# One layer of a hybrid decoder: the first norm and the q, k, v projection merged into one stage of units by token slab, and the output projection in 17 tiles of 128 rows

### What is the reference?

```python
def _block(x, ...):                       # x: rows x 1024
    h = rmsnorm(x, norm_mix)
    (qa, ka, va, za, ba, aa, qb, kb, vb, rb, lrb, gate_a, gate_b) = jnp.split(h @ w_in, idx, axis=-1)
    qkv_a, conv_a_new = causal_dwconv(jnp.concatenate([qa, ka, va], -1), w_conv_a, conv_a_prev)  # 4 taps
    qkv_a = jax.nn.silu(qkv_a.astype(f32))
    qa, ka, va = jnp.split(qkv_a, [HA * DKA, 2 * HA * DKA], axis=-1)    # 4 heads of 128 each
    qa = l2norm(qa.reshape(bsz, t, HA, DKA)) * (DKA ** -0.5)
    ka = l2norm(ka.reshape(bsz, t, HA, DKA))
    beta_a = jax.nn.sigmoid(ba.astype(f32))
    g_a = -jnp.exp(a_log.astype(f32)) * jax.nn.softplus(aa.astype(f32) + dt_bias.astype(f32))
    ...                                   # gated delta rule on q, k, v (o_a), gated linear attention (o_b)
    o_a = rmsnorm(o_a, onorm_a) * jax.nn.silu(za.astype(f32).reshape(bsz, t, HA, DVA))
    o_b = rmsnorm(o_b, onorm_b) * jax.nn.silu(rb.astype(f32).reshape(bsz, t, HB, DVB))
    mix = jax.nn.sigmoid(gate_a) * y_a + jax.nn.sigmoid(gate_b) * y_b
    x = x + mix @ w_o
    h = rmsnorm(x, norm_ffn)
    ...                                   # ConvFFN, final norm
def l2norm(a):
    return a * lax.rsqrt(jnp.sum(a * a, axis=-1, keepdims=True) + EPS)
```

### What was edited?

The two stages become one without a barrier between them. The unit of work is now one block of 128 channels in one slab of about 384 rows: 72 units in 36 pairs, ordered by slab (first q for the first two slabs). A unit is projected with a halo of 3 rows; ACT writes one tap from PSUM to SBUF, DVE adds the other three reading PSUM, and ACT's SiLU writes q, k or v unnormed. POOL squares q and k, and PE sums the squares as matmuls with one column for each row tile. The norm of k goes into per-row factors of the delta rule, once, for all rows; that of q goes into the eps of the output norm (`dve_oq`). Decode rows are convolved apart, on POOL. The output projection goes in 16 tiles of 128 rows and one of 32; 13 lie among the projections and 4 behind them. The removed functions stand in the listing above.

```diff
--- before.py
+++ after.py
...
+CSLABS = [(0, 400)] + [(400 + 384 * s, 384) for s in range(4)] + [(1936, 144)]
...
+        mixed = (0, 1, 8, 2, 3, 9, 4, 5, 10, 6, 7, 11)
+        units = ([(s, cc) for s in (0, 1) for cc in q4] + [(0, cc) for cc in k4]
+                 + [u for i in range(4) for u in ((1, 4 + i), (0, 8 + i))] + [(1, cc) for cc in v4]
+                 + [(s, cc) for s in (2, 3, 5) for cc in mixed] + [(4, cc) for cc in q4 + k4 + v4])
+        NP = len(units) // 2
+        qk_no = {u: i for i, u in enumerate(u for u, (s, cc) in enumerate(units) if cc < 8)}
+        tiles_of = [(0, 4), (4, 7), (7, 10), (10, 13), (13, 16), (16, 18)]
+        roots = [(0, 4), (4, 7), (7, 10), (10, 18)]
+        root_of = [0] * 4 + [1] * 3 + [2] * 3 + [3] * 8
+
+        def halo(s):
+            return 3 if s else 0
+
+        def prompt_cols(s):
+            return min(CSLABS[s][1], NPC - CSLABS[s][0])
+
...
             pool.dma_start(out=wsl[0][:, :, :], in_=w_in_blk(0, 512)).then_inc(ld_wq[0], 16)
-            pool.dma_start(out=wbg[:, :, :], in_=w_in_blk(BA, 8)).then_inc(ld_bg, 16)
-            pool.wait_ge(d_hb, 12)
+            pool_consts()
+            pool.wait_ge(x_in[6], 16)
             for g in (1, 2):
                 pool.dma_start(out=wsl[g][:, :, :], in_=w_in_blk(g * 512, 512)).then_inc(ld_wq[g], 16)
+            pool.dma_start(out=wbg[:, :, :], in_=w_in_blk(BA, 8)).then_inc(ld_bg, 16)
...
+        def pool_square(u):
+            s, cc = units[u]
+            if cc >= 8:
+                return
+            i = qk_no[u]
+            c0, n = CSLABS[s][0], prompt_cols(s)
+            x = qkv(cc, slice(c0, c0 + n))
+            pool.wait_ge(a_sv, u + 1)
+            if i >= NSQ:
+                pool.wait_ge(p_ss, i - NSQ + 1)
+            pool.tensor_tensor(out=sq[i % NSQ][:, 0:n], in0=x, in1=x, op=ALU.mult).then_inc(g_sq, 1)
+
+        def ev_on_act(ti):
+
+            return ti >= 7 or ti % 3 == 2
...
+        def pe_unit(u):
+            s, cc = units[u]
+            c0, n = CSLABS[s]
+            last = tiles_of[s][1] - 1
+            if u >= NPB:
+                pe.wait_ge(d_cv, u - NPB + 1)
+            elif u >= 3:
+                pe.wait_ge(d_pq, 2)
+            if u < 20:
+                pe.wait_ge(ld_wq[cc // 4], 16)
+            if cc % 4 == 0:
+                pe.wait_ge(a_ev, n_ev(last, True))
+                pe.wait_ge(d_ev, n_ev(last, False))
+            w = n + halo(s)
+            for kc in range(8):
+                i = mm(PB[2 + u % NPB][:, 0:w], wsl[cc // 4][:, kc, (cc % 4) * 128:(cc % 4 + 1) * 128], hT[:, kc, c0 - halo(s):c0 + n], kc == 0, kc == 7)
+            i.then_inc(p_pre, 1)
+
+        def pe_ss(u):
+            s, cc = units[u]
+            if cc >= 8:
+                return
+            i = qk_no[u]
+            pe.wait_ge(g_sq, i + 1)
+            for ti in range(tiles_of[s][0], min(tiles_of[s][1], 17)):
+                c0, n = TILES[ti]
+                r0 = c0 - CSLABS[s][0]
+                j = mm(PB[7][0:n, ti * 8 + cc:ti * 8 + cc + 1], sq[i % NSQ][:, r0:r0 + n], ones_f[:, 0:1])
+            j.then_inc(p_ss, 1)
 
...
+        def pe_front():
+            for ti in range(4):
+                pe_tr(ti)
+            pe_history()
+            for p in range(NP):
+                if p == 2:
+                    for ti in (4, 5, 6):
+                        pe_tr(ti)
+                if p == 9:
+                    pe_tr(7)
+                if p == 10:
+                    pe_tr(8)
+                    pe_tr(9)
+                if p == 14:
+                    pe_tr(10)
+                if p == 15:
+                    pe_tr(11)
+                    pe_tr(12)
+                if 16 <= p <= 20:
+                    pe_tr(p - 3)
+                if p == 24:
+                    pe_bg()
+                if p == 28:
                     pe_sums()
-                if p == 3:
-                    pe_dec_bcast()
-                if p < 4:
-                    pe_ss(2 * p)
-                    pe_ss(2 * p + 1)
-            pe.wait_ge(g_pre, 12)
-            pe.wait_ge(s_dve, 9)
-            pe.wait_ge(a_lns, 40)
-            for cc in range(12):
-                i = tr(PB[7 - cc // 4][0:19, (cc % 4) * 128:(cc % 4) * 128 + 128], newA[:, cc, :], ident_f[:, :])
-                if cc % 4 == 3:
-                    i.then_inc(p_cvo, 1)
-
-
...
+        def act_tap(u):
+            s, cc = units[u]
+            n, b = prompt_cols(s), PB[2 + u % NPB]
+            act.wait_ge(p_pre, u + 1)
+            if u >= NCV:
+                act.wait_ge(a_sv, u - NCV + 1)
+            if u == 0:
+                act.wait_ge(d_pq, 2)
+            if s == 5:
+                af(newA[:, cc, :], b[:, n:n + 19], AF.Copy).then_inc(a_new, 1)
+            af(cv[u % NCV][:, 0:n], b[:, halo(s):halo(s) + n], AF.Copy, scale=pq[:, cc, 51:52]).then_inc(a_tap, 1)
+
+        def act_silu(u):
+            s, cc = units[u]
+            c0, n = CSLABS[s][0], prompt_cols(s)
+            act.wait_ge(d_cv, u + 1)
+            af(qkv(cc, slice(c0, c0 + n)), cv[u % NCV][:, 0:n], AF.Silu).then_inc(a_sv, 1)
...
+        def act_key_roots():
+            act.wait_ge(d_ssq, 2)
+            af(rk[:, 0, :, :], ssq[:, :, 4:8], AF.Ln, bias=eps_col[:, 0:1]).then_inc(a_lnk, 1)
+            act.wait_ge(a_lnk, 1)
+            af(rk[:, 1, :, :], rk[:, 0, :, :], AF.Exp, scale=-0.5)
+            af(rk[:, 2, :, :], rk[:, 0, :, :], AF.Exp, scale=-1.0).then_inc(a_rk, 1)
...
+        def conv_tap(u, i):
+            s, cc = units[u]
+            n, b = prompt_cols(s), PB[2 + u % NPB]
+            d = 0 if s else 3 - i
+            src = b[:, i:i + n] if s else b[:, 0:n - d]
+            return stt(cv[u % NCV][:, d:n], src, pq[:, cc, 48 + i:49 + i], cv[u % NCV][:, d:n], ALU.mult, ALU.add)
+
+        def dve_conv(p):
+            u, w = 2 * p, 2 * p + 1
+            if p == 0:
                 dve.wait_ge(d_pq, 2)
-            if cc >= 2:
-                dve.wait_ge(a_sv, cc - 1)
-            ts(cv[:, 0:NPC], p[:, 0:NPC], w(0), ALU.mult)
-            ts(cv[:, DEC0:NT], p[:, 3 + DEC0:3 + NT], w(3), ALU.mult).then_inc(d_cvs, 1)
-            for i in range(1, 4):
-                dve.wait_ge(d_cvs, 3 * cc + i)
-                stt(cv[:, 0:NPC], p[:, i:i + NPC], w(i), cv[:, 0:NPC], ALU.mult, ALU.add)
-                j = stt(cv[:, DEC0:NT], pq[:, cc, 16 * i - 16:16 * i], w(i - 1), cv[:, DEC0:NT], ALU.mult, ALU.add)
-                j.then_inc(d_cvs if i < 3 else d_cv, 1)
...
+        def dve_ssq():
+            dve.wait_ge(p_ss, len(qk_no))
+            dve.tensor_copy(out=ssq[0:16, 0, :], in_=PB[7][0:16, 0:8]).then_inc(d_ssq, 1)
+            dve.tensor_copy(out=ssq[:, 1:17, :], in_=PB[7][:, 8:136].rearrange("p (a b) -> p a b", a=16)).then_inc(d_ssq, 1)
...
+        def dve_key_factors():
+            ts(sca[:, 0:17, 36:40], ssq[:, :, 0:4], EPS, ALU.add, 128.0 * 128.0 * EPS, ALU.mult)
+            dve.wait_ge(a_rk, 1)
+            for slot, root in ((0, 1), (4, 2), (28, 2)):
+                i = tt(sca[:, 0:17, slot:slot + 4], sca[:, 0:17, slot:slot + 4], rk[:, root, :, :], ALU.mult)
+            i.then_inc(d_fac, 1)
+
...
                     dve_decay_sums()
-                if p == 3:
-                    dve_dec_bcast()
-                dve_qk(2 * p)
-                dve_qk(2 * p + 1)
-                dve_conv(2 * p + 3)
-                if p == 0:
-                    dve_log_decay()
-                if p == 1:
+                if p == 34:
                     dve_factors()
-                if p == 2:
-                    dve_dec_diag()
-            dve_conv(10)
-            dve_conv(11)
-            dve.wait_ge(s_dve, 9)
-            dve.wait_ge(a_sv, 12)
-            tt(dvb[:, :, :], decq[:, 8:12, :], dbc[:, 128:192].rearrange("p (h b) -> p h b", h=4), ALU.mult).then_inc(s_dve, 1)
-
-        sp_qkv()
-        pool_qkv()
-        pe_qkv()
-        act_qkv()
-        dve_qkv()
+                if p == NP - 1:
+                    dve_ssq()
+                dve_conv(p)
+            dve_key_factors()
+            dve_dec_bcast()
+
+        sp_front()
+        pool_w_qkv()
+        pool_front()
+        act_load_sdc()
+        act_front()
+        dve_front()
+        pe_front()
         sp.wait_ge(st_out, n_out[0])
         nc.all_engine_barrier()
         sb.top = m_delta
...
             af(w[0:n, 12:13], eps_col[0:n, 0:1], AF.Copy).then_inc(a_ss, 1)
-            act.wait_ge(a_ss, t + 1)
-            af(w[0:n, 4:8], w[0:n, 0:4], AF.Ln, scale=1.0 / 128, bias=eps_col[0:n, 0:1]).then_inc(a_ol, 1)
+            act.wait_ge(d_oq, t + 1)
+            af(w[0:n, 4:8], w[0:n, 0:4], AF.Ln, scale=1.0 / 128).then_inc(a_ol, 1)
...
+        def dve_oq(t):
+            n = TILES[t][1]
+            dve.wait_ge(a_ss, t + 1)
+            tt(sc2[0:n, t % 2, 0:4], sc2[0:n, t % 2, 0:4], sca[0:n, t, 36:40], ALU.add).then_inc(d_oq, 1)
...
                     dve_B(Q, 3)
+                if rec:
+                    dve_oq(R)
                 if dec:
...
 
```

(251 more changed lines are left out.)

386 lines of the change are left out of this document (135 added, 251 removed).

### What does the profiler show before the change?

The page is one execution under the profiler, slowest core; times in us unless marked ns, Lnnn a source line. Parts: engine busy times, 40 slices in busy tenths (PEclk is TensorE's granted clock), DMA queues, the critical chain, the costliest instruction groups (busy, mean ns, idle before and its releaser), DMA issues.

```text
span 1742.8 us, 28961 instructions; the slowest of 8 cores (1718.9 to 1742.8 us)
## 1 busy us (share of the span) xinstructions
PE 1497.8 (86%) x9231; PEld 851.0 (49%) x9262; DVE 1030.2 (59%) x1628; ACT 828.1 (48%) x1918; POOL 343.2 (20%) x294
## 2 busy tenths in 40 slices
PE   1877837887888679999988999999899999999997
PEld 0533324555555435555555555555454554554553
DVE  2776674766667626676665323333467665665668
ACT  3477734665555547777765323333432230230235
POOL 0010014444444202222232112211200000100000
PEclk9898868997999778888887999999999999999999
DMA  8600022002011521214127912211782413312314
GB/s 192 116 1 1 0 36 42 26 26 50 26 25 38 81 59 38 60 50 97 49 61 122 165 40 79 70 34 56 154 237 33 53 19 42 49 24 38 43 24 195
DMA packets 94257, 111.24 MB, mean 64 GB/s; under 512 B 6354, under 2 KB 77522, under 8 KB 94042
## 3 DMA queue, kind: packets, MB, share of 16 engines
q0 software_dynamic: 44768, 37.28, 15.7%
q1 hardware_dynamic: 47528, 71.27, 14.0%
q10 hardware_dynamic: 1816, 0.85, 0.3%
HBM read 115.62 MB, written 31.04 MB: 84 GB/s over the span
## 4 chain that ended last, share of the span: by engine, by line
PE 54%; DVE 5%; issue 3%; ACT 2%; DMA 1%; DVEq 0%; POOL 0%; ACTq 0%; POOLq 0%; SPq 0%
PE pb L114 53%; DVE gtmp L123 1%; DMA wsl<-w_ffn_in 1%; DVE onb L131 1%; PE pb L117 1%; ACT L120 1%; DVE obT L123 1%; DVE fw L123 0%; ACT fE L120 0%; DVE cvf L131 0%; ACT jk L120 0%; DVE xr L123 0%; DMA y_p<-preF 0%; ACT sA L120 0%; DVE oaT L123 0%
## 5 line engine op out<-in xcount | busy, mean ns | idle before, releaser
L114 PE MATMUL pb<-hT,wsl 128*128 128x416 bf16 x2240 | 408.7, 345 | 25.3 <-ACT pre L120 23.4
L114 PEld LDWEIGHTS pb<-hT,wsl 128*128 128x128 bf16 x2240 | 220.6, 99 | 209.7 <-issue 42.5
L120 ACT ACTIVATE preF<-pb 128x416 f32<-128x416 f32 x110 | 56.4, 522 | 277.6 <-PE pb L114 277.4
L114 PE MATMUL pb<-wsl,aT 128*128 128x512 bf16 (+1 forms) x733 | 161.5, 379 | 1.8 <-DVE aT L123 0.8
L123 DVE TENSOR_TENSOR x<-x,pb 128x512 f32<-128x512 f32 (+1 forms) x136 | 93.2, 686 | 55.6 <-PE pb L114 54.2
L114 PEld LDWEIGHTS pb<-wsl,aT 128*128 128x128 bf16 (+1 forms) x748 | 72.2, 98 | 90.7 <-issue 5.1
L123 DVE TENSOR_TENSOR aT<-gu,pb 128x416 bf16<-128x416 bf16 x110 | 61.9, 585 | 89.4 <-PE pb L114 53.4
L131 DVE SCALAR_TENSOR_TENSOR cvf<-preF,pw,cvf 128x2064 f32<-128x2064 f32 x44 | 104.2, 2369 | 4.6
L131 DVE SCALAR_TENSOR_TENSOR cv<-pre,pq,cv 128x2064 f32<-128x2064 f32 x36 | 85.3, 2368 | 3.8
L1533 POOL TENSOR_TENSOR Sgn<-Sgn,gtmp 128x1024 f32<-128x1024 f32 x16 | 37.9, 2369 | 242.3 <-DVE gtmp L123 242.3
L114 PE MATMUL pb<-wv,hT 128*128 128x512 bf16 (+1 forms) x272 | 83.0, 460 | 3.0 <-issue 2.8
(11 more groups left out here) (310 smaller groups left out, 2959.9 us busy)
## 6 DMA issues: line engine op xcount, KB each, us to landing
wsl<-w_ffn_in POOLq DMA_DIRECT2D x22, 512.0 KB, 9.4
x1d<-xr SPq DMA_DIRECT2D x20, 416.0 KB
xst<-xp SPq DMA_DIRECT2D x16, 512.0 KB, 11.1
Sg<-sg SPq DMA_DIRECT2D x16, 512.0 KB, 5.8
ng_s<-Sgn SPq DMA_DIRECT2D x16, 512.0 KB, 4.6
x<-x1d SPq DMA_DIRECT2D x16, 512.0 KB, 17.6
y_p<-preF SPq DMA_DIRECT2D x15, 512.0 KB, 2.6
xr<-xp SPq DMA_DIRECT2D x18, 416.0 KB
```

The costliest lines, as they stand in the source:

```text
L114: return pe.matmul(out, lhsT=lhsT, rhs=rhs, start=first, stop=last)
L120: return act.activation(out=out, in_=in_, func=func, **kw)
```

### How long did it take before?

| | |
|---|---|
| time, median of 3 runs | 1742.42 us (1740.48 to 1745.44) |
| the profiled execution: its time | 1745.52 us |
| the profiled execution: span, slowest core (core 6) | 1742.8 us |
| spans of the 8 cores | 1718.9 to 1742.8 us |
| busy: PE / DVE / ACT / POOL | 86% / 59% / 48% / 20% |
| mean granted TensorE clock, core 6 | 0.924 |

### Faster or slower?

Change in run time: -3.5%.

The kernel took 1683.07 us (median) against 1743.26 for the kernel before: a ratio of 0.965, 95% interval 0.9632 to 0.9668, so 60 us or 3.5% faster. The profiled execution took 1682.2 us, with a span of 1680.5 us on its slowest core (core 5).

The account below looks back on a forecast made before the run. PE was to bound the new front stage with about 170 us from the first unit at 37 us, DVE close under it. From 1742 us, minus 38 (front stage), minus 11 (output projection), plus 4 (delta stage): 1697 us, between 1678 and 1722.

Parts of the forecast that it names:

- No engine is full before, they wait for each other: Old front stage, 81 to 235 us: PE busy 117 us of 154, DVE 112, ACT 109, waiting for each other.
- the rings of two: Old front stage: the two-buffer rings were said to make the engines wait for each other; no separate size given.
- The front stage ends 38 us earlier, at 212 instead of 250 us: First norm with q, k, v: short units five banks deep nearly fill one engine, a gain of 38 us.
- The first unit: Start of the new front stage's units, put at 37 us, from which PE needs about 170 us.
- The sums on PE: Front stage: 136 one-column f32 matmuls, 272 passes, put at 36 to 70 us, say 50, against 40 before.
- the lower bound: Sums of squares on PE: 0.135 us a pass, busy time over count in the decode step, making 36 us.
- DVE's work: New front stage: 216 smaller taps, the first tap and multiplies; about 120 us of taps, 150 us in all.
- PE is the limit of the new stage, DVE close under it: New front stage: PE needs about 170 us from the first unit on, DVE about 150 us.
- The order fills the engines: New front stage: short units, five banks deep, should let one engine nearly fill, so the stage ends near 212 us.
- The output projection gains 11 us: Output projection: 512-column matmuls issue every 0.23 us whatever their rows; 320 become 272, a gain of 11 us.
- The added step on DVE in the delta stage costs 4 us: Delta stage: a new DVE step ahead of each output root costs some 4 us.
- The way to the other side, a PE clock at its lower level: Front stage: projection near 200 us, short matmuls 70, stage end near 300, kernel about 1785; slower given 0.06.

### Why the prediction had the direction and size right, and the front stage too small

The main cause of the 60 us is in the front stage (first norm, q, k and v), which ends 54.4 us earlier, at 187.2 us instead of 241.6 (medians over the cores): the l2 norm of q and k left the path on which DVE waited for ACT. In the kernel before, DVE was idle for 42 of the 154 us from 81 to 235 us, and for 38.4 of them it stood ahead of the multiplies of q and k, waiting for a root that took ACT a square, PE a wide sum and ACT again Ln and Exp; the multiplies took 18.6 us more. The kernel before with only that norm left out, its order, long taps and rings of two untouched, ends the stage at 186.4 us, with no such wait left. The new kernel still computes the norm, but cheaply: squares on POOL (41 us of its time), one-column sums on PE (35 us), one root for all rows, factors folded into the delta rule. When work of the old size (squares and two more passes) was put back on ACT in the new order, the stage ended 30.5 us later.

What each step of the forecast of 1697 us (1678 to 1722) was worth:

- **No engine is full before, they wait for each other.** Right: in 60 to 130 us none was busy for more than 55 of 70 us. With the norm left out DVE rises to 62. But the forecast named the rings of two as the reason. With the norm gone they did no harm; what DVE waited for was the root, at the end of the long way of a block through SiLU, square, wide sum, Ln and Exp. Whether deeper rings, or multiplies placed later among the taps, would have hidden that wait with the norm in place was not tried.
- **The front stage ends 38 us earlier, at 212 instead of 250 us.** The step that missed: 54.4 us, at 187.2 instead of 241.6. The 250 was the end on the slowest core; on that core it was 250.6 us before and 184.9 after. Three terms were sized too large. The first unit was put at 37 us and came at 29.6. The sums on PE were put at 50 us, the middle between a busy share of 0.135 us and a mean of 0.265 for each pass, where the trace has 34.8 us for 256 passes, 0.136 each, though the mean of one is 0.256. So the lower bound was the right size: passes overlap, and only busy time over count adds up. DVE's work was put at 150 us and was 132 from 30 to 187 us, with 110 for the taps instead of 120.
- **PE is the limit of the new stage, DVE close under it.** Half right. DVE is the fullest from 60 to 130 us (64 of 70 us), PE from 130 to 180 us (50 of 50, some 17 of them at the lower clock). Leaving out 88 of the 136 sums, 24 us of PE work by 0.136 us a pass, ended the stage only 3.3 us earlier. So the 15 us by which the sums were put too high explain little of the miss, though start and sums together make 22 of the 25 us between 212 and 187: that these two add up so well is partly luck. The Trainium skill (Perfetto Trace Analysis, Identifying the Most-Contended Engine) warns that matmul busy time is a poor measure of how near PE is to its limit. PE was busy for 141 of the 157 us from 30 to 187 us and looked full, and the 3.3 us agree with the warning.
- **The order fills the engines.** It is needed, but how much of the saving it makes is not shown. With all first-norm tiles ahead of the units the stage ends at 219.6 us, 32 later, since PE then waits for x, roots and scaling until 82 us; but the kernel before had its first units from 39.2 us on, so that is a stricter order than the old one. And the old order without the norm and the new order with the cheap norm end within 1 us of each other. The Trainium skill (Perfetto Trace Analysis, Optimization Strategy) says that a kernel whose most-contended engine changes over time may gain from interleaving its regimes; the 32 us agree.
- **The output projection gains 11 us.** Right for the stage: it is 10.4 us shorter, and with tiles of 104 rows put back it is again 288.0 us from its first matmul to its last output tile, against 277.6. 48 matmuls at 0.23 us make 11. The whole time rose by only 5 us in that run, 1687.9 against 1683.1.
- **The added step on DVE in the delta stage costs 4 us.** Near: without it that stage takes 338.6 us, and with it 339.8 to 343.8 in five profiles, so it costs 1 to 5 us. In the whole time it can't be seen (a ratio of 0.9645 without it, 0.965 with it).
- **The way to the other side, a PE clock at its lower level.** It did not come: in 60 to 130 us core 5 was granted 1.00, against 0.91 on core 6 before. From there to 180 us it falls only between 140 and 160, to 0.56 and 0.59, behind the short matmuls for the gate columns.

The time came out 14 us under the forecast. The front stage is 16 us better than forecast; the delta stage (3 us more than forecast), the FFN (3 more), the output projection (1 more) and the gated linear attention (4 less) nearly cancel.

Left open: whether the cheap norm would be free in the old order too, and what each of its parts (squares, sums, roots, multiplies) was worth there; what the 144 short matmuls for the gate columns and the lower clock behind them cost; and the 2.9 us that the FFN took more in the one profiled execution. In every later run with the same code there it took 464 to 465 us, as before.

### What carries over to other kernels?

When no engine of a stage is more than four fifths busy, look at what the fullest ones stand waiting for. Here it was the norm of q and k, whose multiply on DVE stood behind the longest way round the engines. Leave just that part out once: it showed 55 us, as much as the whole change gained in the stage, with the old order still in place. Then check the limit in pieces of the new stage, not over all of it, since sums that PE does beside a full DVE cost next to nothing. A factor per row (a norm of k or q) can be cheaper folded into scalars that exist already than as a pass over all elements: here the multiplies (18.6 us of DVE) and the roots over all elements (39 us of Ln and Exp on ACT) went away.

### What did the runs show of the hardware?

- An f32 matmul with a 128x128 stationary operand and one moving column comes as two passes; 256 passes kept PE busy for 34.8 us, 0.136 us each. Summing 128 rows that way costs about as much in all as the wide sums did (80 passes of 416 columns, 40.0 us).
- POOL squares 128x384 from bf16 to f32 in 0.98 to 1.00 us on average. Its 48 squares (32 of them of that size) didn't slow DVE: a tap over 384 columns took 605 ns beside them, and 608 ns in the kernel in which ACT took the squares and POOL none (core 1 of both).
- A tap on DVE costs some 0.21 us for the instruction and 1.02 to 1.04 ns a column, from PSUM (344 ns for 128 columns, 604 for 384) as from SBUF (228 ns for 16, 2368 for 2064).
- Behind the 144 matmuls of 8 columns for the gates, a burst of 3.7 us, PE's granted clock fell, wherever the burst stood, with PE busy nearly all the time (core 5). In the kernel after it ran from 137.1 to 140.8 us, and the clock was 0.56 and 0.59 from 140 to 160. With the norm ahead of the units it ran from 167.6 to 171.3 us, and the clock was 0.60 and 0.54 from 170 to 190. With ACT's work put back it ran from 154.1 to 157.9 us, and the clock was 0.50 and 0.61 from 160 to 180. That the burst is the cause is not shown, as no run moved it alone.
